# Retention's output norm: value weights centred, mean square alone, root on GpSimd, scaling and gate in one operation

### What does this kernel compute?

```python
def head_group_norm(t, g):          # over a head's 128 columns
    ...
    return (t - mu) * lax.rsqrt(var + NORM_EPS) * g.astype(jnp.float32)

def retention_chunkwise(q, k, v, log_gamma):
    ...
    inner = jnp.einsum('nbhij,nbhjv->nbhiv', jnp.einsum('nbhid,nbhjd->nbhij', qc, kc) * decay, vc)
    def step(R, xs):
        q_c, k_c, v_c = xs
        o = jnp.einsum('bhik,bhkv->bhiv', q_c * xi[..., None], R)
        R = g_chunk * R + jnp.einsum('bhjk,bhjv->bhkv', k_c * zeta[..., None], v_c)
        return R, o
    ...

def hybrid_mixer(...):
    p = (h @ w_in).astype(f32)
    ...
    r_f = retention_chunkwise(rq, rk, rv, lg[0])
    r_b = to_bwd(retention_chunkwise(to_bwd(rq), to_bwd(rk), to_bwd(rv), lg[1]))
    o_ret = head_group_norm(r_f + r_b, ret_norm_g) * jax.nn.silu(rg.reshape(b, tl, N_HEADS_RET, HEAD_DIM))
    ...
```

### What does the change do?

The weight columns of the values are centred in place: over each head's 128 columns their mean is subtracted, by VectorE, for the first pass during the last DeltaNet head, for the second during the first output pass. The norm then divides by the root of the mean square. ScalarE squares with accumulation, head by head; GpSimd makes the root as a power of -0.5 (no Ln and Exp); VectorE multiplies by the root and the gate in one operation, head by head, one turn later than the norm was before. One of the two products of the transposed queries with the decays moves from GpSimd to VectorE. The product `ry` gets two buffers, and the squares are bf16. For the first four token blocks of the second norm the root also moves from ScalarE to GpSimd.

```diff
@@
-        osq = vring[:, 0:2, :].rearrange("p a x -> p (a x)").bitcast(F32).rearrange("p (g x) -> p g x", x=128)
-        ry = vring[:, 2, :].rearrange("p (g x) -> p g x", x=128)
+        osq, *ry = [vring[:, i, :].rearrange("p (g x) -> p g x", x=128) for i in range(3)]
@@ pe_sumproj
+            pe.wait_ge(*v_mid.at(p, 3))
@@ pe_back
             pe.wait_ge(*r_of.at(p, min(n + 1, NO - 1)))
+            if n == NO - 1:
+                pe.wait_ge(*r_yT.at(p, n - 1))
             pe.wait_ge(*r_y.at(p, n))
@@ act_outs
-                    act.copy(fl(of[n % 2]), banks[7][:, :])
...
-                    act.activation(fl(osq), banks[7][:, :], AF.Square).then_inc(*r_of.up((p, n)))
+                    act.copy(fl(of[n % 2]), banks[7][:, :]).then_inc(*r_of.up((p, n)))
...
+                n = i - 2
+                if 0 <= n < NO:
+                    act_roots(act, p, n)
...
-                n = i - 2
-                if 0 <= n < NO:
-                    st = rst[n % 2]
-                    act.wait_ge(*r_var.at(p, n))
-                    act.activation(st[:, 3, :], st[:, 1, :], AF.Ln, bias=EPS).then_inc(*r_rs.up(("ln", p, n)))
-                    act.wait_ge(*r_rs.at("ln", p, n))
-                    act.activation(st[:, 3, :], st[:, 3, :], AF.Exp, scale=-0.5).then_inc(*r_rs.up((p, n)))
+        def act_roots(act, p, n):
...
+            act.wait_ge(*r_of.at(p, n))
+            for g in range(4):
+                m = act.activation(osq[:, g, :], of[n % 2][:, g, :], AF.Square, accum_out=rst[n % 2][:, 0, g:g + 1])
+            m.then_inc(*r_sq.up((p, n)))
@@ act_norm
+            if blk < 4:
+                return
@@ dve
+                if sl["h"] == 3 and sl["rel"] in VM:
+                    dve_middle(dve, 0, VM[sl["rel"]])
+        def dve_middle(dve, p, y):
+            ks = slice(2 * y, 2 * y + 2)
+            w = rwk[:, ks, 256:512].rearrange("p k (h x) -> p k h x", h=2)
+            dve.wait_ge(*d_rwk.at(p))
+            dve.tensor_reduce(vsum[:, ks, :], w).then_inc(*v_sum.up((p, y)))
+            dve.wait_ge(*v_sum.at(p, y))
+            dve.scalar_tensor_tensor(w, vsum[:, ks, :].unsqueeze(3).to_broadcast([128, 2, 2, 128]), -1.0 / HD, w, ALU.mult, ALU.add).then_inc(*v_mid.up((p, y)))
+
+        def dve_ry(dve, p, n):
+            dve.wait_ge(*r_rs.at(p, n))
+            dve.wait_ge(*r_zs.at(p, n))
...
+            for g in range(4):
+                m = dve.scalar_tensor_tensor(ry[n % 2][:, g, :], of[n % 2][:, g, :], rst[n % 2][:, 2, g:g + 1], rzs[n % 3][:, g, :], ALU.mult, ALU.mult)
+            m.then_inc(*r_y.up((p, n)))
@@ dve_outs, after the rotation of pair i
+                if 0 <= i - 3 < NO:
+                    dve_ry(dve, p, i - 3)
...
-                    dve.wait_ge(*r_of.at(p, n))
-                    dve.tensor_reduce(st[:, 0, :], of[n % 2])
-                    dve.tensor_reduce(st[:, 1, :], osq).then_inc(*r_sum.up((p, n)))
...
+                    dve.wait_ge(*r_kq.at(p, n))
+                    dve.tensor_tensor(q01[n % 2][:, 1, :, :].rearrange("p (j h) x -> p j h x", j=2), kqT[n % 2][:, 1, :, :].rearrange("p (j h) x -> p j h x", j=2),
+                                      arow[:, 1, 2 * p:2 * p + 2, :].unsqueeze(1).to_broadcast([128, 2, 2, 128]), ALU.mult).then_inc(*r_q1.up((p, n)))
                     dve.wait_ge(*r_qk.at(p, n))
...
-                    dve.tensor_scalar(st[:, 0, :], st[:, 0, :], 1.0 / HD, None, ALU.mult).then_inc(*r_var.up(("mean", p, n)))
...
-                    dve.tensor_tensor(st[:, 2, :], st[:, 0, :], st[:, 0, :], ALU.mult).then_inc(*r_var.up(("m2", p, n)))
...
-                    dve.scalar_tensor_tensor(st[:, 1, :], st[:, 1, :], 1.0 / HD, st[:, 2, :], ALU.mult, ALU.subtract).then_inc(*r_var.up((p, n)))
...
-                    for g in range(4):
-                        m = dve.tensor_scalar(of[n % 2][:, g, :], of[n % 2][:, g, :], st[:, 0, g:g + 1], st[:, 3, g:g + 1], ALU.subtract, ALU.mult)
-                    m.then_inc(*r_xn.up((p, n)))
+                if not p and 3 <= i < 7:
+                    dve_middle(dve, 1, i - 3)
@@ pool_outs: the order in a turn is now root, decayed keys, rotated queries, product
+                if 0 <= i - 3 < NO:
+                    pool_root(pool, p, i - 3)
+                if i + 1 < NO:
+                    pool_decayed(pool, p, i + 1)
...
+                    if i:
+                        pool.wait_ge(*r_tr.at(p, i - 1))
...
-                    for d in range(2):
-                        m = pool.tensor_tensor(q01[n % 2][:, d, :, :].rearrange("p (j h) x -> p j h x", j=2), kqT[n % 2][:, 1, :, :].rearrange("p (j h) x -> p j h x", j=2),
...
-                    pool.wait_ge(*r_xn.at(p, n))
-                    pool.tensor_tensor(ry, of[n % 2], rzs[n % 3][:], ALU.mult).then_inc(*r_y.up((p, n)))
+                    pool.tensor_tensor(q01[n % 2][:, 0, :, :].rearrange("p (j h) x -> p j h x", j=2), kqT[n % 2][:, 1, :, :].rearrange("p (j h) x -> p j h x", j=2),
...
+                if p and i >= NO:
+                    pool_norm(pool, i - NO)
...
+        def pool_root(pool, p, n):
+            st = rst[n % 2]
+            pool.wait_ge(*r_sq.at(p, n))
+            pool.tensor_scalar(st[:, 1, :], st[:, 0, :], 1.0 / HD, EPS, ALU.mult, ALU.add).then_inc(*r_var.up((p, n)))
+            pool.wait_ge(*r_var.at(p, n))
+            pool.tensor_tensor(st[:, 2, :], st[:, 1, :], mhalf[:], ALU.pow).then_inc(*r_rs.up((p, n)))
```

More of the change, by code:

```diff
@@ L258, in build @@
         fss = [SB(top, "fss%d" % i, [128, 4], F32) for i in range(2)]
+        mhalf = SB(top, "mhalf", [128, 4], F32); vsum = SB(top, "vsum", [128, 8, 2], F32)
         yT = SB(top, "yT", [128, 8, 2048], BF16)
@@ L270, in build @@
         adw = [flat[:, i * 8192:(i + 1) * 8192].bitcast(F32).rearrange("p (k x) -> p k x", x=512) for i in range(4)]
-        cv = SB(esB, "cv", [128, 16], F32); mhalf = SB(esB, "mhalf", [128, 4], F32)
+        cv = SB(esB, "cv", [128, 16], F32)
         lmf = yT[:, 6:8, :].rearrange("p a x -> p (a x)")[:, 0:14 * 256].bitcast(F32)
@@ L392, in build @@
         r_q = sig("r_q"); r_z = sig("r_z"); r_qrot = sig("r_qrot"); r_qt = sig("r_qt"); r_zs = sig("r_zs"); r_tr = sig("r_tr"); r_kq = sig("r_kq")
-        r_kd1 = sig("r_kd1"); r_kv1 = sig("r_kv1"); r_q01 = sig("r_q01"); r_qk = sig("r_qk"); r_qkm = sig("r_qkm"); r_o = sig("r_o")
-        r_of = sig("r_of"); r_sum = sig("r_sum"); r_var = sig("r_var"); r_rs = sig("r_rs"); r_xn = sig("r_xn"); r_y = sig("r_y"); r_yp = sig("r_yp"); r_yT = sig("r_yT")
+        r_kd1 = sig("r_kd1"); r_kv1 = sig("r_kv1"); r_q0 = sig("r_q0"); r_q1 = sig("r_q1"); r_qk = sig("r_qk"); r_qkm = sig("r_qkm"); r_o = sig("r_o")
+        r_of = sig("r_of"); r_sq = sig("r_sq"); r_var = sig("r_var"); r_rs = sig("r_rs"); r_y = sig("r_y"); v_sum = sig("v_sum"); v_mid = sig("v_mid"); r_yp = sig("r_yp"); r_yT = sig("r_yT")
         d_row = sig("d_row"); d_wo = (d_xt + d_adw)[0:8]; d_ob = [sig("d_ob%d" % i) for i in range(2)]; wo_dve = yp.later();
-        d_x1 = [sig("d_x1%d" % i) for i in range(8)]; x1p = xp.later(); x1_ok = inv.later(); f_rstd = dec.later(); f_xn = m_ok.later()
+        d_x1 = [sig("d_x1%d" % i) for i in range(8)]; x1p = xp.later(); x1_ok = inv.later(); f_rstd = dec.later(); f_pool = eye.later(); f_xn = m_ok.later()
         f_tr = edp.later(); f_ha = x_ok.later(); f_hd = qk_ok.later(); d_wst = [sig("d_wst%d" % i) for i in range(3)]
@@ L420, in build @@
         TY = {12: 0, 13: 1, 15: 2, 18: 3}
+        VM = {68: 0, 71: 1, 74: 2, 77: 3}
         def is_conv(x):
@@ L1158, in pe_rows @@
             c0 = outs[n] - OWN0
-            pe.wait_ge(*r_q01.at(p, n))
+            pe.wait_ge(*r_q0.at(p, n))
+            pe.wait_ge(*r_q1.at(p, n))
             pe.wait_ge(*r_S0b.at(p, OWN1 - 1))
@@ L1213, in pe_back @@
             pe.wait_ge(*r_of.at(p, min(n + 1, NO - 1)))
+            if n == NO - 1:
+                pe.wait_ge(*r_yT.at(p, n - 1))
             pe.wait_ge(*r_y.at(p, n))
             for g in range(4):
-                m = pe.transpose(bank16(7)[:, g * 128:(g + 1) * 128], ry[:, g, :], idb[:])
+                m = pe.transpose(bank16(7)[:, g * 128:(g + 1) * 128], ry[n % 2][:, g, :], idb[:])
             m.then_inc(*r_yp.up((p, n)))
@@ L1647, in act_sums @@
                         if p and u < 3:
-                            act.wait_ge(*r_sum.at(p - 1, NO - 1))
                             act.wait_ge(*r_yp.at(p - 1, NO - 1))
@@ L1686, in act_outs @@
                     act.copy(kqT[n % 2][:].rearrange("p a g x -> p (a g x)"), bank16(4)[:, :]).then_inc(*r_kq.up((p, n)))
+                n = i - 2
+                if 0 <= n < NO:
+                    act_roots(act, p, n)
+                n = i - 1
                 if i < NO:
@@ L1715, in act_outs @@
                         act_h2T(act, i - NO - 1)
+        def act_roots(act, p, n):
+            if n == 0:
+                act.wait_ge(*r_kv.at(p, NS - 1))
+            else:
+                act.wait_ge(*r_sq.at(p, n - 1))
+            act.wait_ge(*r_of.at(p, n))
```

(61 more changed lines are left out.)

### What does the profiler show before the change?

The page is one execution under the profiler, slowest core; times in us unless marked ns, Lnnn a source line. Parts: engine busy times, 40 slices in busy tenths (PEclk is TensorE's granted clock), DMA queues, the critical chain, the costliest instruction groups (busy, mean ns, idle before and its releaser), DMA issues. The chain is left out here.

```text
span 1728.9 us, 35640 instructions; the slowest of 8 cores (1721.1 to 1728.9 us)
## 1 busy us (share of the span) xinstructions
PE 1561.4 (90%) x14174; PEld 981.6 (57%) x14174; DVE 1027.8 (59%) x2696; ACT 783.8 (45%) x2199; POOL 575.4 (33%) x779
## 2 busy tenths in 40 slices
PE   6698899999999999999979879867989999999998
PEld 1465576667666766556748767753434444444443
DVE  0584678987898789766755784895543232232222
ACT  0563456665666566443453571474331351341211
POOL 1131443354335333322227766771210121121110
PEclk9799999999999999899979999997999999999999
DMA  9961001000100000236312222234999797796791
GB/s 264 251 154 13 8 8 14 8 2 8 14 8 2 2 8 9 93 98 142 104 30 26 26 24 66 84 50 109 195 201 164 122 118 126 122 117 103 109 110 49
DMA packets 155685, 136.67 MB, mean 79 GB/s; under 512 B 22272, under 2 KB 138624, under 8 KB 155520
## 3 DMA queue, kind: packets, MB, share of 16 engines
q0 software_dynamic: 117808, 55.68, 27.4%
q1 hardware_dynamic: 37712, 78.70, 14.1%
HBM read 181.65 MB, written 8.39 MB: 110 GB/s over the span
## 5 line engine op out<-in xcount | busy, mean ns | idle before, releaser
L138 DVE CAST_PREDICATED yT<-lm,bank 128x256 bf16<-128x256 uint8 (+1 forms) x728 | 281.2, 410 | 112.2 <-PE bank L107 110.2
L107 PE MATMUL bank<-yT,hT 128*128 128x512 bf16 x1408 | 313.5, 384 | 11.3 <-DMA hT<-w_fi 9.3
L107 PEld LDWEIGHTS bank<-yT,hT 128*128 128x128 bf16 x1408 | 138.1, 99 | 180.1 <-issue 17.5
L147 POOL DMA_DIRECT2D hT<-w_fi x88 | 77.9, 890 | 406.7 <-PE bank L107 406.7
L107 PE MATMUL bank<-hT,wqk 128*128 128x512 bf16 (+2 forms) x736 | 200.2, 369 | 0.6 <-DVE kT L132 0.6
L116 ACT CAST Xs<-bank 128x128 bf16<-128x128 f32 x624 | 143.6, 271 | 51.4 <-PE bank L107 44.8
L107 PEld LDWEIGHTS bank<-yT,Xs 128*128 128x128 bf16 x1248 | 106.9, 98 | 102.3 <-ACT Xs L116 57.8
L122 POOL TENSOR_TENSOR Ks<-ktg,neG 128x256 bf16<-128x256 bf16 x104 | 63.6, 612 | 299.9 <-DVE ktg L119 295.3
L107 PE MATMUL bank<-yT,Xs 128*128 128x64 bf16 x1248 | 147.0, 196 | 14.3 <-ACT Xs L116 13.0
L113 ACT ACTIVATE sg<-bank 128x512 bf16<-128x512 f32 x88 | 52.5, 597 | 229.7 <-PE bank L107 229.6
L122 DVE TENSOR_TENSOR hT<-bank,sg 128x512 bf16<-128x512 f32 x64 | 44.2, 691 | 176.4 <-PE bank L107 149.8
(11 more groups left out here) (246 smaller groups left out, 3349.5 us busy)
## 6 DMA issues: line engine op xcount, KB each, us to landing
hT<-w_fi POOLq DMA_DIRECT2D x88, 512.0 KB, 8.7
xt<-xs SPq DMA_DIRECT2D x34, 512.0 KB, 9.2
ob<-w_fo SPq DMA_DIRECT2D x22, 512.0 KB, 8.0
hT<-ada_w SPq DMA_DIRECT2D x8, 1024.0 KB, 16.8
kT<-ada_w SPq DMA_DIRECT2D x8, 1024.0 KB, 5.9
vtok<-ada_w SPq DMA_DIRECT2D x8, 1024.0 KB, 5.8
out<-ob SPq DMA_DIRECT2D x16, 512.0 KB, 2.9
wqk<-w_in POOLq DMA_DIRECT2D x16, 256.0 KB, 6.3
```

Source lines behind the costliest of these rows:

```text
L107: return self.carry(self.real.matmul(out, lhsT, rhs, start=start, stop=stop)) if self.real else Nothing()
L138: return self.carry(self.real.copy_predicated(out, mask, data)) if self.real else Nothing()
L147: return self.real.dma_start(out=out, in_=in_)
```

### What were the times without the change?

| | |
|---|---|
| timed runs | 1831.0, 1888.56, 1743.11 us (median 1831.0) |
| profiled execution, its own time | 1730.53 us |
| its span | 1728.9 us |
| TensorE matmul busy | 1561.4 us (90%) |
| VectorE busy | 1027.8 us (59%) |
| ScalarE busy | 783.8 us (45%), of it 92.4 us in 72 table loads |
| GpSimd busy | 575.4 us (33%) |
| mean granted TensorE clock | 0.96 of full speed |

### Faster or slower?

The kernel needs nearly the same time, 0.35% more.

Over 20 runs each the changed kernel took 1749.42 us in the median (1735.86 to 1898.05) and the kernel before 1751.09 us (1730.09 to 1922.06). The ratio is 1.0035, 95% interval 1.0021 to 1.0048; it leaves out the executions in which a die ran at a much lower clock, while the medians count them, which is why the medians point slightly the other way. On another chip, in a second set of runs, the ratio was 1.0047 (1.0028 to 1.0067), with 1737.84 us against 1731.06 us. The change makes the kernel about 0.4% slower.

What follows compares the result with a forecast made beforehand. A circle of short waits bounded the output passes, and TensorE would bound them afterwards. Idle time 22 us, tail 4 and clock 2, less centring 3, gave 25 us: from 1831 to 1806 us, range 1700 to 1840 us.

Steps and rivals of the forecast that it cites:

- a circle of short waits: Output passes before the change: waits through VectorE, ScalarE and GpSimd set about 7.7 us per chunk pair, TensorE alone some 5.5.
- every engine then has 4.8 to 5.6 us per pair: Output passes after the change: work is spread so evenly that TensorE bounds, with some waits left.
- the 22 us of TensorE's idle time that were to go: Output passes: about two thirds of TensorE's 33.7 us of idle time in 115 us were to vanish.
- the table loads on ScalarE: Output passes: dropping Ln and Exp removes two loads a pair, 12 loads of 1.28 us in the stretch.
- the shorter tail: End of the second output pass: it was to get shorter, a gain of 4 us.
- the 33.7 us of idle time: Output passes before: TensorE idle in five stretches, 4.0, 8.4, 7.3, 5.7 and 8.3 us, within 115 us.
- centring is mostly hidden: Weight centring on VectorE, 1.4 us eight times: mostly hidden behind other work, costing 3 us.
- a steadier clock: TensorE's clock, at 0.74 to 0.94 in the idle stretches, was to get steadier, a gain of 2 us.
- The rival: Output passes: gated product behind the next pair's rotation delays bank 7, 2 us on 16 pairs, 1863 us; slower: 0.06.

### Why was the prediction wrong?

The forecast was 25 us faster (1.4%). The kernel became 0.35% slower on one chip (interval 0.21 to 0.48%) and 0.47% on another. The main cause is that the four gated products of a pair, put on VectorE with both tiles in SBUF, are held up by GpSimd: beside a busy GpSimd one took 868 ns, beside an idle one 345 ns. With the second tile read from PSUM instead, and nothing else changed, the product took 339 ns on average, the stages added up to 18.2 us less, and the kernel took 0.9928 of the time before where the changed kernel takes 1.0047 (each beside the kernel before, on two chips). Two smaller costs were sized wrong as well: centring the weights (11.6 us) and the order of GpSimd's list in the last turns (10.0 us).

The measured 1749.42 us lies inside the stated range of 1700 to 1840 us, but so does the kernel before, at 1751.09 us: the range was that wide because three timed runs of the kernel before, 1831 us in the median, spread over 8%, and that it held bears out nothing of the mechanism.

- **That a circle of short waits, and not one engine, set the pace of 7.7 us per pair before.** The tiny statistics, the wait for the root and the gate on GpSimd were in that circle; with them gone the second output pass went from 54.6 to 46.0 us. Which of them gave how much was not separated. That no engine was full was read from the mildest stretch: in the second pass the kernel before had VectorE busy for 23.07 of 25 and 18.60 of 20 us, so VectorE was near its limit already. And 7.7 us at 21.0 us busy in 25 leave TensorE some 6.5 us a pair, not 5.5; no row carried the overlaps that were taken out.
- **That every engine then has 4.8 to 5.6 us per pair, so that TensorE bounds.** This is the step that failed. The sum took the four products at the length of the four scalings they replaced, 343 ns each. Those scalings never ran beside a working GpSimd, which was waiting for their result, and read one tile only; the products read two, and 45 of 64 ran beside a busy GpSimd. A steady turn took 7.5 to 8.0 us, and over 22 us of such turns VectorE was busy for 21.54: it bounds, not TensorE. So of the 22 us of TensorE's idle time that were to go, the output passes gave 10.9, and the turnaround between them took 4.7 back. The count of the other engines was near: by the same 22 us, a turn of 8.0 us held 5.9 us of TensorE, 5.7 of GpSimd and 4.4 of ScalarE (estimates from the windows view), and with the products freed of GpSimd, the centring gone and the roots put first, a turn took 5.6 us. The Trainium skill, "SBUF — State Buffer", section "Who interferes with whom", says that a VectorE instruction with two SBUF inputs contends with a GpSimd instruction that reads SBUF, and that one with at most one SBUF input, outside the two-port modes, does not. The trace agrees on both: 868 against 345 ns with two, 341 against 340 ns with one.
- **That the table loads on ScalarE, 1.28 us twice a pair, were worth something.** In the output passes they were not, as long as VectorE set the pace. With Ln and Exp put back on ScalarE, loads and all, the two output passes took 46.1 and 45.4 us against 46.4 and 46.0, and the kernel as a whole was faster, 1.0010 against 1.0047, by a tail without the wait in GpSimd's list. The loads lay in ScalarE's idle time and nearly filled it: ScalarE was busy for 20.20 of 22 us, 7.3 us a turn. At the pace that was forecast, 5.6 us, ScalarE would then have been the limit (an estimate from that row), so the forecast needed their removal.
- **That the shorter tail would give 4 us.** It cost 6.2 us instead. GpSimd works its list in order, and the last two roots of retention stood in it behind the roots of the second norm, which wait for the output projection. TensorE idled 4.9 and 5.1 us for them. With the two roots put first the tail went from 48.0 to 37.3 us, 4.5 us less than before the change: the gain that was forecast was there and lay behind the wrong neighbour in the list. The 4 us were also counted in part twice, as 8.3 of the 33.7 us of idle time were read from that tail (1160 to 1180 us).
- **That centring is mostly hidden and takes 3 us.** Its direction was right, its size was not: left out, 11.6 us come back, as much as its 10.9 us on VectorE. The half under DeltaNet was as exposed (5.9 us) as the half under retention (5.0 us).
- **That a steadier clock would give 2 us.** Not seen: the cores' mean clock was 0.960 to 0.968 in the profile of before and 0.960 to 0.965 in the profile of the changed kernel without the long stretches at 0.81.
- **The rival, that the product behind the rotation holds up bank 7 by 2 us on each of 16 pairs.** TensorE does wait for it, 17.8 us at 12 pairs or 1.5 us a pair (core 2, 1000 to 1165 us), but it had waited for the gate product on GpSimd before, 10.7 us at 10 pairs in the same window, so only some 0.4 us a pair was new. The place in the list was the smaller part of it: from the same place the shorter product cost TensorE 8.3 us at 13 pairs.

The three costs add up: without the collision, the centring and the wrong order the kernel took 0.9787 of the time before, 39.7 us less in the stages than the changed kernel, where the three alone gave 18.2, 11.6 and 10.0 us. The mean and the gate are missing from that version's result, so it shows what was eaten and is no kernel to use. The turnaround between the passes (25.5 to 30.2 us) needs no cause of its own, since reading the second tile from PSUM took it to 22.6 us.

### What carries over to other kernels?

When an operation moves to VectorE with both its tiles in SBUF, take its length from rows in which such an operation, with two tiles, had GpSimd working beside it (here 868 ns and not 345), since a neighbour that waited for the old operation gives a length that the new one will not have. When work moves to an engine with an in-order list, read what stands ahead of it there in every stage, the last turns above all, and what that waits for. Removing a table load, or any long instruction, is worth nothing until the engine that makes it is the one waited for; it becomes so as soon as the others get short enough, so compare its list with the pace that is hoped for.

### What did the runs show of the hardware?

- A 128x128 product with a per-row scalar on VectorE took 345 ns alone, 868 ns with two tiles in SBUF beside a working GpSimd, and 339 ns with one of the two in PSUM. GpSimd pays less visibly: its decay product took 1.67 us instead of 1.16 us where it ran beside VectorE's own decay product, also of two SBUF tiles, in the tail.
- TensorE was granted 0.81 of full speed, neither of its two levels of 1.2 and 2.4 GHz, in stretches of some 160 us, with short breaks, on all eight cores of one profile of the changed kernel. The first pass's sums took 73.4 us in them instead of 64.0. The same kernel on another chip had 5.1 us of it on two cores. The Trainium skill, "TensorE: Matmul & The Clock Gate", section "Seeing it yourself", tells of a third state of 13/16 (81.2%) by a peak-current limit on a whole die. The level agrees, the whole die does not: in the timed run of 1748.73 us the mean clock was 0.950 and 0.944 on cores 0 and 1 but 0.963 on cores 2 and 3 of the same die, and 0.948 and 0.951 on cores 4 and 5 but 0.961 and 0.963 on cores 6 and 7. In the profile, too, cores 2 and 3 entered it some 137 us later than cores 0 and 1, each counted from its own start.
- GpSimd's power of -0.5 on 128x4 elements took 1.0 us, and its scaling ahead of it 0.19 us; ScalarE's Ln and Exp on the same took 0.44 us together, without their table loads.
